# The norm of the q blocks on ScalarE, head by head, instead of one product on VectorE

### What does this kernel compute?

```python
def _rms_norm(x, w):
    r = lax.rsqrt(jnp.mean(xf * xf, axis=-1, keepdims=True) + EPS)
    return (xf * r) * w

def _layer(...):
    xn = _rms_norm(h, norm_w)
    p = jnp.einsum('ntd,de->nte', xn, w_in)          # 1024 -> 8704 columns
    q, k, v, z_a, b, c, hc, z_b, g_a, g_b = jnp.split(p, ...)
    q = _rope(_rms_norm(q.reshape(n, t, 16, 64), q_norm_w), pos)
    k = _rope(_rms_norm(k.reshape(n, t, 4, 64), k_norm_w), pos)
    o_a = attend(q, k, v, sinks)                      # window of 128, 4 kv heads
    u = c * hc
    o_b = b * causal_conv3(u)
    mixed = sigmoid(g_a) * ((o_a * silu(z_a)) @ w_proj_a) \
          + sigmoid(g_b) * ((o_b * silu(z_b)) @ w_proj_b)
    return h + mixed @ w_out, k, v, u
```

### What was edited?

For the q blocks VectorE's product is left out. ScalarE makes eight copies of 64 columns instead, each with its head's reciprocal root as scale, at the same event of its own list, behind the logarithm and the exponential of the next block. The k and v blocks keep the product on VectorE.

```diff
@@ ScalarE, event ("Q", t), behind the reciprocal root of block t - 2 @@
+                    n = t - 3
+                    if 0 <= n < NQ and QITEMS[n][0] != "kv":
+                        e.wait_ge(s_rs, n + 1)
+                        e.wait_ge(s_rq, n + 1)
+                        e.wait_ge(d_qT[n % NQB], 16 * (n // NQB))
+                        for h in range(8):
+                            ins = e.activation(out=qb[n % NQB][:, h * 64:(h + 1) * 64], in_=qr[n % 3][:, h * 64:(h + 1) * 64],
+                                               func=AF.Copy, scale=rq[n % 2][:, h:h + 1])
+                        ins.then_inc(s_qn, 1)
@@ VectorE, event ("Q", t) @@
                     n = t - 3
-                    if 0 <= n < NQ:
+                    if 0 <= n < NQ and QITEMS[n][0] == "kv":
                         kind, u = QITEMS[n]
```

### Where does the old version spend its time?

The page is one execution under the profiler, slowest core; times in us unless marked ns, Lnnn a source line. Parts: engine busy times, 40 slices in busy tenths (PEclk is TensorE's granted clock), DMA queues, the critical chain, the costliest instruction groups (busy, mean ns, idle before and its releaser), DMA issues.

```text
span 804.1 us, 15104 instructions; the slowest of 8 cores (796.1 to 804.1 us)
## 1 busy us (share of the span) xinstructions
PE 753.7 (94%) x4804; PEld 385.0 (48%) x4804; DVE 498.8 (62%) x823; ACT 313.9 (39%) x629; POOL 94.6 (12%) x193
## 2 busy tenths in 40 slices
PE   1789999999899998989999989999899999999998
PEld 1444454454444444446555656665444444444443
DVE  1466577889989899964788566776533332333433
ACT  3566545444444444455555445555111111111000
POOL 2212236010101001100000111111211111100000
PEclk9999999999999999999999999999999999999999
DMA  8846661182626527490324544445633339600983
GB/s 201 207 125 155 118 94 29 28 153 52 105 51 111 96 52 104 77 148 2 54 40 68 69 76 75 74 79 73 122 63 53 52 48 190 116 15 14 338 287 147
DMA packets 72621, 79.65 MB, mean 99 GB/s; under 512 B 47648, under 2 KB 48288, under 8 KB 71904
## 3 DMA queue, kind: packets, MB, share of 16 engines
q0 software_dynamic: 17968, 35.32, 29.2%
q1 hardware_dynamic: 54576, 43.37, 20.5%
HBM read 93.78 MB, written 13.51 MB: 133 GB/s over the span
## 4 chain that ended last, share of the span: by engine, by line
PE 71%; DVE 12%; issue 7%; DMA 4%; ACT 3%; DVEq 1%; SPq 0%; POOL 0%; ACTq 0%; POOLq 0%
PE p_pair L676 26%; PE p_pair L536 20%; PE p_pair L693 7%; PE p_pair L553 7%; PE p_pair L596 6%; DMA s_oT<-s_onb 2%; DVE s_tCS L1091 2%; PE p_pair L577 2%; DMA s_xbuf<-xin 2%; PE p_pair L626 1%; DVE s_qb L1111 1%; DVE s_qr L1076 1%; PE p_pair L637 1%; DVE s_PT L879 1%; PE p_pair L513 1%
## 5 line engine op out<-in xcount | busy, mean ns | idle before, releaser
L536 PE MATMUL p_pair<-s_xnT,s_ring 128*128 128x512 bf16 (+2 forms) x1280 | 259.0, 356 | 12.0 <-DVE s_gbuf L908 4.0
L536 PEld LDWEIGHTS p_pair<-s_xnT,s_ring 128*128 128x128 bf16 x1280 | 117.7, 100 | 135.8 <-issue 23.7
L676 PE MATMUL p_pair<-s_xnT,s_ring 128*128 128x512 bf16 x512 | 121.0, 379 | 1.7 <-DVE s_sgb L999 1.7
L553 PE MATMUL p_pair<-s_wqkv,s_xnT 128*128 128x512 bf16 x416 | 98.3, 380 | 0.0
L823 ACT ACTIVATE s_PT<-p_pair 128x1024 bf16<-128x1024 f32 x66 | 67.6, 1024 | 42.7 <-PE p_pair L577 41.2
L676 PEld LDWEIGHTS p_pair<-s_xnT,s_ring 128*128 128x128 bf16 x512 | 49.6, 98 | 58.8 <-issue 2.2
L596 PE MATMUL p_pair<-s_xnT,s_wza 128*128 128x256 bf16 (+1 forms) x576 | 71.2, 269 | 2.5 <-DVE s_za L985 2.5
L1200 POOL DMA_DIRECT2D s_ring<-w_g x64 | 33.9, 538 | 326.0 <-PE p_pair L637 129.5
L999 DVE SCALAR_TENSOR_TENSOR s_sgb<-s_sgb,p_pair 128x512 f32<-128x512 f32 x32 | 21.9, 686 | 67.9 <-PE p_pair L676 67.9
L553 PEld LDWEIGHTS p_pair<-s_wqkv,s_xnT 128*128 128x128 bf16 x416 | 40.5, 98 | 47.7 <-issue 1.0
L676 PE MATMUL p_pair<-s_obT,s_ring 128*128 128x512 bf16 x256 | 61.4, 383 | 0.5 <-DVE s_sga L992 0.5
(11 more groups left out here) (110 smaller groups left out, 866.3 us busy)
## 6 DMA issues: line engine op xcount, KB each, us to landing
s_ring<-w_g POOLq DMA_DIRECT2D x64, 256.0 KB, 5.4
s_xbuf<-xin SPq DMA_DIRECT2D x18, 512.0 KB, 6.6
s_xo<-xin SPq DMA_DIRECT2D x17, 512.0 KB, 9.1
y<-s_xo SPq DMA_DIRECT2D x34, 256.0 KB, 5.0
s_ring<-w_b POOLq DMA_DIRECT2D x32, 256.0 KB, 6.5
s_wqkv<-w_qkv POOLq DMA_DIRECT2D x6, 512.0 KB, 8.6
s_wza<-w_za POOLq DMA_DIRECT2D x8, 256.0 KB, 7.4
s_wo<-w_o POOLq DMA_DIRECT2D x2, 1024.0 KB, 15.4
```

The source lines that it names most:

```text
L536: ins = e.matmul(o, lhsT=ring[ch % RING][:, kk, :], rhs=xnT[:, kk, c0:c0 + width], start=(kk == 0), stop=(kk == 7))
L553: ins = e.matmul(bank(Q_BANK[t % 4]), lhsT=xnT[:, k, ucol(u)], rhs=wqkv[w % 2][:, k, :], start=(k == 0), stop=(k == 7))
L676: ins = e.matmul(merge_bank(*ev), lhsT=ring[ch % RING][:, k, :], rhs=(xnT, qT, xnT, obT)[ty][:, k, c0:c0 + 512], start=(k == 0), stop=(k = ...
```

### How long did it take before?

| stretch, us | TensorE busy | VectorE busy | ScalarE busy | granted clock |
|---|---|---|---|---|
| whole span | 753.7 (94%) | 498.8 (62%) | 313.9 (39%) | 0.992 (mean) |
| 180 to 200 | 20.00 | 18.09 | 9.25 | 1.00 |
| 200 to 220 | 17.95 | 19.62 | 10.33 | 1.00 |
| 220 to 240 | 19.48 | 17.31 | 7.64 | 0.91 |
| 280 to 300 | 19.69 | 18.91 | 9.92 | 1.00 |
| 300 to 320 | 17.19 | 18.02 | 9.60 | 1.00 |
| 320 to 340 | 19.38 | 18.86 | 7.35 | 0.91 |

### What happened to the run time?

The kernel now needs 0.98% less time.

The changed kernel took 796.62 us (median of 4 runs, 794.75 to 798.0) against 803.72 us. The ratio to the kernel before is 0.9902, with a 95% interval of 0.9884 to 0.9919: about 7 to 8 us, 1%, faster. Executions in a slower state, in which the cores of one die show a lower clock and the time is longer (892.43 us of the kernel before, for one), are left out of every time here. The span of the slowest core is 796.8 us, and the eight cores lie between 788.9 and 796.8 us (796.1 to 804.1 before).

A forecast was written before the change was run, and what follows sets the result against it. VectorE was taken to bound the q blocks, and TensorE after the change. Of 7.2 us of waits and 3.6 us of lost clock about 7 us should come back from 803.72 us: 797 us, range 792 to 804.

The forecast's parts named there:

- 7.2 us of waits: TensorE's waits ending at VectorE in the q blocks, 4.0 + 3.2 us; with the lost clock, about 7 us should come back.
- ScalarE's arithmetic: Eight copies per q block, about 0.26 us each, 4.2 us per period; ScalarE goes from 5.2 to 9.4 us, under 10.4.
- The rival: Copies in the q blocks start 0.35 us apart, ScalarE needs 10.8 us per period; about 807 us, chance of slower 0.13.
- 0.3 us in each period: In the q blocks VectorE holds TensorE back by some 0.3 us per period, 10.65 us against TensorE's 10.4.
- The clock's part: Two slices of the q blocks where the granted clock fell to 0.91, about 1.8 us each, 3.6 us of lost clock.

### Why was the prediction right?

**The main cause: VectorE was the engine that came last in the q blocks, and 23 us of it were taken off.** The change took the kernel from 803.72 to 796.62 us and the q, k and v blocks, from their first matmul to the start of their last, from 224.5 to 216.2 us. With the change in place and one more VectorE operation of the same length per q block (34 of 681 ns, 23.2 us), the kernel took 809.01 us, and the q blocks 226.0 to 228.1 us. With that operation in 18 of the 34 blocks it took 800.71 us. The norm stayed on ScalarE in both, so it is VectorE's load and not the place where the norm is made.

**The two loads, apart.** Four kernels make a table: the product (or an equal operation) on VectorE or not, and many copies on ScalarE or not.

| | ScalarE: none, or one copy of 512 | ScalarE: eight copies of 64 |
|---|---|---|
| VectorE with the 23 us | 803.7 us (before), q blocks 224.3 (medians of the cores) | 809.0 us, q blocks 227.7 |
| VectorE without them | 792.6 us (one copy, one head's root for all), q blocks 214.2 | 796.6 us (the change), q blocks 216.2 |

Taking the load off VectorE is worth 11 to 12 us in either column (803.7 - 792.6, 809.0 - 796.6); the eight copies cost 4 to 5 us in either row. (The kernel with one copy still has 0.72 us of it per block on ScalarE.) The forecast of 797 us was right for the net. It had put the loss in the kernel before at 7.2 us of waits and 3.6 us of low clock, 10.8 us in all, and that size was right: with one copy per block TensorE has no wait left among the q blocks, and the kernel is 11.1 us faster than before. But it expected only 7 of these us back, without saying what keeps the rest. The term that was missing is a price for ScalarE's copies, which were to fall mostly into its idle time: they keep about 4 us. That the net came out so near is in this part luck.

**ScalarE's arithmetic held.** The forecast estimated 350 ns per copy and 0.26 us from start to start; measured were 335 and 241 ns (eight copies take 2.02 us), so 2.0 us per block, and one idle stretch of 1.36 us remains in each period of 10.36 us. The Trainium skill, "ScalarE: Activation LUTs", in the section "What ACT_TABLE_LOAD costs", gives 186 ns + 0.833 ns a column + 93 ns for an operand that is one value per partition, and an overlap of 93 ns between successive ones. That makes 332 ns and 239 ns for 64 columns, an estimate from that page; the trace agrees with 335 and 241 ns. The rival, that copies start no sooner than 0.35 us apart and ScalarE becomes last, did not come true, but the margin was only those 1.36 us: with twelve copies instead of eight per block, about 2 us more per period, ScalarE was busy 19.45 of 20 us and the kernel took 816.3 to 816.65 us.

**But room on average is not room everywhere.** The two waits of 0.70 us that TensorE still has among the q blocks come at the small tile of 128 columns, that of the sample tokens. The chain of waits of the changed kernel, 255 to 268 us, runs through the copies there:

```profile
257.77 0.43 ACT s_qb L811 x2
...
258.25 0.54 ACT s_qb L811 x2
...
258.96 0.81 ACT s_qb L811 x3
...
259.85 0.63 ACT s_ybuf L755
...
263.64 0.74 DVE s_ybuf L908
264.38 0.61 DVE s_gbuf L917
...
265.12 2.93 PE p_pair L536 x24
```

The third tap of the convolution (L755) stands behind the copies in ScalarE's list, VectorE waits for the tap, and TensorE for VectorE's gate. A third wait stands at a tile of 512 columns just behind the last q block; the chain there runs through the copies and the tap as well:

```profile
336.65 8.58 PE L536 MATMUL p_pair<-s_xnT,s_ring 128*128 128x512 bf16 x39 [1.84 <-DVE s_gbuf L917]
```

The three, 0.70 + 0.70 + 1.84 us, are the 3.2 us of TensorE's waits that the change left; with one copy per block they are gone and the kernel takes 792.64 us. No run moved the tap ahead of the copies.

**The loss was not 0.3 us in each period, as forecast, but a backlog that came due at the small tile.** A full period of the kernel before holds 9.66 us of VectorE's work and 0.99 us in which it waits for the third tap, which itself waits for VectorE's product ahead of it: 10.65 us together, while VectorE's work alone would have fitted into TensorE's 10.36 us. So VectorE ran 0.3 us behind in each full tile, but TensorE mostly didn't notice, since a bank was still free. ScalarE's taps and TensorE's matmuls of two successive tiles, before, with 10.65 us between the taps and 10.35 us between the matmuls, and no wait of TensorE:

```profile
252.36 0.72 ACT L755 ACTIVATE s_ybuf<-s_ubuf,s_convw 128x512 f32<-128x512 f32 x1 [0.36 <-DVE s_ubuf L952]
263.01 0.72 ACT L755 ACTIVATE s_ybuf<-s_ubuf,s_convw 128x512 f32<-128x512 f32 x1 [0.36 <-DVE s_ubuf L952]
```

```profile
250.28 3.62 PE L536 MATMUL p_pair<-s_xnT,s_ring 128*128 128x512 bf16 x16
260.63 3.62 PE L536 MATMUL p_pair<-s_xnT,s_ring 128*128 128x512 bf16 x16
```

Of its 5.9 us of waits among the q blocks 5.6 stood at the small tiles (2.56 + 0.37 + 2.68) and 0.31 at a full one. Where the next tile has 128 columns, TensorE is done with it in a fraction of the time, VectorE still has the full tile and the q blocks to do, and TensorE stands. The timeline of the kernel before around the first such place:

```profile
216.89 1.06 PE L536 MATMUL p_pair<-s_xnT,s_ring 128*128 128x130 bf16 x16
...
219.10 0.68 DVE L1111 TENSOR_TENSOR s_qb<-s_qr,s_rq 128x512 bf16<-128x512 f32 x1
219.70 0.68 DVE L917 TENSOR_TENSOR s_ybuf<-s_ybuf,p_pair 128x512 f32<-128x512 f32 x1
...
220.52 3.84 PE L536 MATMUL p_pair<-s_xnT,s_ring 128*128 128x128 bf16 x16 [2.56 <-DVE s_ybuf L917]
```

The 16 matmuls of 130 columns take 1.06 us, then TensorE waits 2.56 us for VectorE's product with b, which stands right behind the norm's product that the change takes away. The busy times from 196 to 221 us (columns: length, TensorE, weight load, VectorE, ScalarE, GpSimd, clock, DMA, GB/s), before:

```profile
196.00:221.00 25.00, 22.44 (x129) 11.07 (x128) 24.45 (x36) 11.12 (x30) 2.14 (x4) 1.00 0.54 94
```

and after, where VectorE and ScalarE both stay below TensorE:

```profile
196.00:221.00 25.00, 24.87 (x140) 12.20 (x138) 22.80 (x35) 22.99 (x81) 2.14 (x4) 1.00 0.56 94
```

This is also why half of the load on VectorE cost 4 us: in a full period of the changed kernel VectorE has about 8.5 us of work (10.36 less its one wait of 1.90 us for the third tap), and 0.7 us more would fit; at the small tile TensorE leaves no such time. With half of the load TensorE waited 7.3 us between 160 and 345 us instead of 3.2, on one core each, and these 4.1 us are what the kernel got slower by (800.71 against 796.62).

**The clock's part, right in kind.** On the slowest core of the kernel before, a second long wait, at the small tile near 319 us, is followed by matmuls that take 4.61 us where the changed kernel has the same 24 in 2.93 us:

```profile
319.44 4.61 PE L536 MATMUL p_pair<-s_xnT,s_ring 128*128 128x128 bf16 x24 [2.68 <-DVE s_gbuf L908]
```

In both places the granted clock is 0.50 in stretches of 2 us (222 to 224 and 321 to 323 us), the lower of TensorE's two levels, 1.2 instead of 2.4 GHz. On that core the two falls cost about 1.7 us each: 3.84 us against 2.33 us for the 16 matmuls behind the first wait (2.33 us on core 3, whose clock stayed at 1.00 there) and 1.91 against 1.73 us for the eight after them; 4.61 against 2.93 us behind the second. With 4.5 us less of waits among the q blocks (2.56 + 0.37 + 0.31 + 2.68 before, 0.70 + 0.70 after) that makes 7.9 of the 8.3 us that its q blocks became shorter. The forecast had 1.8 us for each fall. That the waits bring the falls about is read from their coming together: the changed kernel, on its slowest core, has no wait over 1.84 us and no fall between 160 and 340 us (clock 1.00 in every stretch of 20 us), and with VectorE's load back in another place the clock fell to 0.91 in three such stretches. But a wait did not always bring a fall, as the last section shows.

### What carries over to other kernels?

Work that is moved off the engine that comes last pays, but what it costs where it arrives is a term of its own: here 11 to 12 us against 4 to 5 us, because eight copies of 64 columns fill 2.0 us and the convolution's tap stands behind them, where one of 512 columns, at 722 ns, leaves TensorE no wait at all. Read the limit at the place where the waits are (here the tile of 128 columns, where TensorE runs ahead), not from a full period: by the average half of VectorE's load should have cost nothing, and it cost 4 us. Before loading an engine that is far from busy, count its operations by their start-to-start time and see what stands behind them in its list.

### What did the runs show of the hardware that was not expected?

The same wait did not always bring the granted clock down. In the kernel before, core 3 had its two long waits, 2.57 and 2.68 us, at the same small tiles as core 0 with 2.56 and 2.68 us, and its clock stayed at 1.00 while the clock of the other seven fell. Two stretches of core 3 and of core 1 (columns as above):

```profile
212.00:232.00 20.00, 17.43 (x105) 8.85 (x104) 17.94 (x31) 9.29 (x28) 0.53 (x1) 1.00 0.48 81
312.00:332.00 20.00, 16.95 (x92) 7.75 (x89) 18.86 (x33) 10.03 (x30) 2.11 (x4) 1.00 0.49 91
```

```profile
212.00:232.00 20.00, 17.44 (x98) 8.76 (x96) 17.23 (x30) 8.32 (x26) 0.53 (x1) 0.91 0.41 78
312.00:332.00 20.00, 17.32 (x93) 8.65 (x91) 18.86 (x32) 9.60 (x29) 2.12 (x4) 0.91 0.37 69
```

Core 3's q blocks took 222.0 us, the others' 224.2 to 224.5, so the falls are worth 2.2 to 2.5 us net (with a slower TensorE the later waits shrink: at the small tile between the two, 0.37 us on core 0 and 1.23 us on core 3). With half of VectorE's load back, a wait of 1.93 us brought a fall on core 0 (q blocks 220.7 us) and none on core 7 (219.3 us). Why one core is spared stays open; no run was made for it.
